# A two-block model on one core: experts with stacked rows, two linears moved, one split given to GpSimd

## The chip, the cores and the metric

The kernel runs on one core of one Trainium2 chip. The metric is the time of one execution in microseconds (us), the median of several runs. Engines: PE is TensorE, PEld its weight loads, DVE VectorE, ACT ScalarE, POOL GpSimd, SP SyncE. SyncE only issues transfers. All data is fp32; "split" means that a value is kept as a high part in the rounded type fp32r and a low part (value minus high), so that a product is made of a few fp32r matmuls.

## The reference

Two transformer blocks over 512 tokens of width 1024.

- Block 1: a mixer of windowed attention, dilated attention ("B") and latent attention ("C"), a linear out ("O") and a norm; then a mixture of 32 experts. Each token goes to 2 experts of one group of 8: `(silu(x @ w_gate[e]) * (x @ w_up[e])) @ w_down[e]`, with w_gate and w_up 1024x256 and w_down 256x1024, weighted, added up, and normed.
- Block 2, two layers: the first has the even mixer, which joins grouped-query attention (8 query, 2 key heads, "gq") and a gated memory of 4 heads of width 128 ("ml"); its linear out is "mix0". Then cross attention and a convolutional feed-forward net. The second layer has other mixers and is not touched.

The gated memory needs queries, keys, values (vm), an output gate `sigmoid(om)` (og), and a forget gate whose log-sigmoid is summed along the tokens.

## The kernel before, in words

Each engine runs one program, written out stage by stage (`tensor_program`, `scalar_program`, `vector_program`, `gpsimd_program`, `sync_program`). Engines meet by semaphores: `after(event)` waits for a named event, `end` and `meet` let all engines wait for the end of a stage. There is no planner; the order of the calls is the order of the work.

**Linears.** `plan` cuts the weights of a stage into pieces of at most 2048 columns per partition (1 MB). SyncE loads a piece into one of two raw buffers; ScalarE casts it to the high half (`scalar_split`, L405 to L410), VectorE subtracts to get the low half (`vector_split`, L412 to L415), both into one of two pairs of halves; TensorE runs three fp32r matmuls per 128x128x512 product (`tensor_linear`, L349 to L351). A piece's halves may be written once TensorE has read the piece two before. `early` pieces are split in quarters of 512 columns during the attention ahead (`scalar_early`, `vector_early`), as `follows` says.

**Experts** (`sync_expert` L1418 to `vector_experts` L1682). Each expert has a block of 64 rows in a padded list of 47 blocks (15 spare ones, for experts with more than 64 rows). Routing works out a row number for each of the 1024 token copies (`dest`, L1576). GpSimd scatters the token numbers to DRAM (`token_of_row`), reads them back, TensorE turns the list, and GpSimd then gathers the 64 rows of each expert from a DRAM copy of the tokens (L1598). Per expert: TensorE turns the rows (8 transposes), multiplies 64 stationary columns by 128x512 of gate and up weights for 8 parts of the width in fp32 (two recorded matmuls per product), turns the 64x256 hidden rows, and multiplies them by down (4 fp32 products). ScalarE applies silu and copies out, VectorE multiplies and copies out, GpSimd stores the 64 output rows to DRAM. SyncE loads gate, up and down of 1 MB each into four buffers; a buffer of gate and up is filled again when TensorE has read it. Gate and up lie in runs of 1 KB, down in runs of 4 KB. GpSimd also copies tokens over the spare blocks' output rows during routing, and at the end gathers the output rows of each token (L1791).

**Grouped queries and gated memory.** `tensor_gq` L1876 runs the linear gq, waits until the heads are normed and rotated (three blocks of 128 tokens on VectorE, one on GpSimd, `rotate_heads`), turns the heads (L675) and runs the attention of 32 steps. Then all engines meet, and `tensor_ml` L1966 runs four linears (queries, keys, vm, og), waits for the log-sigmoid of the forget gate, sums it along the tokens (40 small matmuls), broadcasts its rows (64 matmuls) and runs an attention of 32 steps. During that attention ScalarE and VectorE split the two first pieces of mix0.

Of the kernel before, what the change touches and what calls it, by code (L numbers as in the profile page):

```python
# [10 lines left out]
U32 = mybir.dt.uint32  # L11
# [223 lines left out]
N_GU = N_DOWN = 4  # L235
N_XG, AHEAD, N_YO = 5, 4, 3
# [3 lines left out]
def build(nc, I, OFF, COL, out):  # L240
    ctx = ExitStack()
    with ctx:
# [26 lines left out]
        WR_IN, X_OUT, CLEAR, LIST_IN, REST = (landing(n) for n in ("w_route", "tokens", "cleared", "listed", "rest"))  # L269
# [6 lines left out]
        for tag in ("first", "over"):  # L276
# [3 lines left out]
            lanes.append(Lane(tag, tallies, [landing(f"{tag}_gate_up{i}") for i in range(N_GU)],  # L280
# [15 lines left out]
        x = kept.tile("x", [P, NB, D])  # L296
        y = kept.tile("y", [P, NB, D])
# [4 lines left out]
        token_u = kept.tile("token_u", [ROWS, N_SLOT_BLOCKS], U32)  # L302
# [162 lines left out]
        def scalar_linear(a, stage, empty, then=None, between={}):  # L465
            for n, i, t in linear_steps(stage, then):
# [8 lines left out]
        def vector_linear(v, stage, empty, then=None, between={}):  # L475
            for n, i, t in linear_steps(stage, then):
# [4 lines left out]
                if t is not None:  # L481
                    for o in range(len(linear[stage, KV][t]["outs"])):
                        empty(v, t, o)

# [18 lines left out]
        def vector_early(v, stage, part=None):  # L503
            for q, (i, c, first, last) in enumerate(quarters(stage)):
                if part in (None, q):
# [3 lines left out]
                        *(VECTOR.up("w lo", i) if last else VECTOR.up()))  # L509

# [384 lines left out]
        plan("ml", *[task(ev, c0, 512, feats(4)) for c0 in (768, 1280)], task(ev, 1792, 512), task(ev, 2304, 512), early=2)  # L895
# [232 lines left out]

        def gpsimd_b(g):
# [3 lines left out]
            g.memset(pairs[0:HD, :, 1, :], 0.0).then_inc(*GPSIMD.up("B", "zero"))  # L1133
            end("B", "pool")
# [18 lines left out]
        def scalar_b(a):  # L1153
# [8 lines left out]
            meet(a, "B")  # L1162

        def vector_b(v):
# [11 lines left out]
            meet(v, "B")  # L1176

# [210 lines left out]
        x_dram = nc.dram_tensor("tokens", (T, D), F32, kind="Internal").ap()  # L1388
        token_of = nc.dram_tensor("token_of_row", (N_SLOT_BLOCKS * ROWS, 1), F32, kind="Internal").ap()
        y_dram = nc.dram_tensor("expert_rows", (N_SLOT_BLOCKS * ROWS, D), F32, kind="Internal").ap()  # L1390
        mem = region(w_at)
        gu_tiles = [mem.tile(f"gate_up{i}", [P, KD * 2 * D_EXPERT]) for i in range(N_GU)]
        down_tiles = [mem.tile(f"down{i}", [P, 2 * D]) for i in range(N_DOWN)]
# [17 lines left out]
        zrow = mem.tile("zrow", [N_SLOT_BLOCKS, ROWS])  # L1411
        back = mem.tile("back", [N_SLOT_BLOCKS, ROWS])
        iota = con("iota")

        def expert_source(w, e):
# [1427 lines left out]
```

## Time and profile before

| | |
|---|---|
| Median of 3 runs | 2794.93 us (2792.8 to 2795.38) |
| Profiled execution | 2791.3 us, span 2789.5 |
| PE busy | 2400.8 us, 86% |
| PEld | 1826.4 us, 65% |
| DVE | 1203.4 us, 43% |
| ACT | 892.9 us, 32% |
| POOL | 167.3 us, 6% |
| TensorE clock granted, mean | 0.922 of full |
| DMA | 293.81 MB, mean 105 GB/s |
| Chain that ended last | PE 50%, DVE 9%, ACT 4%, issue 3% |

Times within the profile are counted from the span's start. A share of busy time is a mean over stages with different limits, so each stage is read by itself: windows give the busy time of each engine in a stretch, the timeline the order of the instructions, waits who waited for whom. In the list of groups, a line L410 is the line of the helper that issued the instruction.

### The profile page before, as it was taken

What the parts mean: (1) busy time and instruction counts of PE and PEld (TensorE: products, weight loads), DVE (VectorE), ACT (ScalarE), POOL (GpSimd) and SP (SyncE); (2) the same over time, 40 slices, a digit from 0 to 9 for tenths busy, and PEclk for the clock granted to TensorE, in tenths of its full rate; (3) what the DMA queues carried; (4) which work ended last, traced back from release to release, by engine and by line L of the source; (5) the groups of instructions that cost most, each with busy time, mean ns of one, the idle gap of its engine ahead of it and who ended that gap; (6) DMA issues with size and microseconds to landing.
All of it is one profiled execution on the core that took longest, in us unless ns stands there. A gap on an engine that the chain in (4) does not pass through costs nothing.

```text
span 2789.5 us, 28812 instructions
## 1 busy us (share of the span) xinstructions
PE 2400.8 (86%) x11309; PEld 1826.4 (65%) x11309; DVE 1203.4 (43%) x2281; ACT 892.9 (32%) x1496; POOL 167.3 (6%) x154
## 2 busy tenths in 40 slices
PE   7999687499999257986988999989889588899999
PEld 5788465333333056875877888768777477788877
DVE  1325353211111356338564555334655746455533
ACT  2323242011111225223444333232443444433322
POOL 2000000211110210000000000003000000000000
PEclk8799888599999679988999999999999899999999
DMA  7320020789997310100221333223110022222321
GB/s 227 109 70 20 1 75 23 270 263 320 321 320 249 117 47 31 61 31 31 91 67 55 106 94 102 91 100 105 60 44 16 16 77 87 63 91 93 103 91 76
DMA packets 196060, 293.81 MB, mean 105 GB/s; under 512 B 16836, under 2 KB 149988, under 8 KB 195248
## 3 DMA queue, kind: packets, MB, share of 16 engines
q1 hardware_dynamic: 179824, 242.32, 27.2%
q0 software_dynamic: 16096, 49.59, 5.1%
q8 instruction: 93, 1.52, 0.2%
q14 instruction: 47, 0.38, 0.0%
HBM read 275.27 MB, written 23.93 MB: 107 GB/s over the span
## 4 chain that ended last, share of the span: by engine, by line
PE 50%; DVE 9%; ACT 4%; issue 3%; DMA 0%; POOL 0%; DVEq 0%; POOLq 0%; ACTq 0%
PE bank L349 14%; PE bank L351 14%; PE bank L350 14%; PE bank L345 6%; PE bank L533 2%; PE bank L731 1%; DVE prob_df L794 1%; ACT w_hi L501 1%; DVE prob_na L794 0%; DVE prob_ml L2068 0%; DMA rows<-expert_rows,dest 0%; DVE w_lo L508 0%; ACT w_hi L410 0%; DVE w_lo L415 0%; DVE r L1804 0%
## 5 line engine op out<-in xcount | busy, mean ns | idle before, releaser
L415 DVE TENSOR_TENSOR w_lo<-raw,w_hi 128x2048 fp32r<-128x2048 f32 (+1 forms) x107 | 244.2, 2282 | 415.9 <-ACT w_hi L410 415.9
L349 PE MATMUL bank<-hT_hi,w_hi 128*128 128x512 f32 x888 | 347.6, 391 | 1.1 <-issue 1.1
L350 PE MATMUL bank<-hT_lo,w_hi 128*128 128x512 f32 x888 | 346.9, 391 | 0.0
L351 PE MATMUL bank<-hT_hi,w_lo 128*128 128x512 f32 x888 | 346.6, 390 | 0.0
L410 ACT CAST w_hi<-raw 128x2048 fp32r<-128x2048 f32 (+1 forms) x107 | 202.6, 1893 | 416.3 <-PE bank L351 416.3
L349 PE MATMUL bank<-w_hi,hT_hi 128*128 128x512 f32 (+4 forms) x832 | 299.7, 360 | 4.7 <-DVE hT_lo L551 3.1
L351 PE MATMUL bank<-w_hi,hT_lo 128*128 128x512 f32 (+4 forms) x832 | 298.8, 359 | 0.0
L350 PE MATMUL bank<-w_lo,hT_hi 128*128 128x512 f32 (+4 forms) x832 | 298.7, 359 | 0.0
L345 PE MATMUL bank<-gate_up,xgT 128*64 128x512 f32 x512 | 228.2, 599 | 0.8 <-ACT xgT L1663 0.8
L349 PEld LDWEIGHTS bank<-hT_hi,w_hi 128*128 128x128 f32 x888 | 167.7, 189 | 37.3 <-issue 2.9
L351 PEld LDWEIGHTS bank<-hT_hi,w_lo 128*128 128x128 f32 x888 | 167.5, 189 | 35.3
L350 PEld LDWEIGHTS bank<-hT_lo,w_hi 128*128 128x128 f32 x888 | 167.6, 189 | 34.7
L349 PEld LDWEIGHTS bank<-w_hi,hT_hi 128*128 128x128 f32 x832 | 157.0, 189 | 28.1 <-DVE hT_lo L551 3.7
L351 PEld LDWEIGHTS bank<-w_hi,hT_lo 128*128 128x128 f32 x832 | 157.0, 189 | 22.7
L350 PEld LDWEIGHTS bank<-w_lo,hT_hi 128*128 128x128 f32 x832 | 157.0, 189 | 22.4
L345 PEld LDWEIGHTS bank<-gate_up,xgT 128*64 128x64 f32 x512 | 67.9, 138 | 135.3 <-issue 133.1
L349 PE MATMUL bank<-w_hi,hk_hi 128*128 128x512 f32 x352 | 139.5, 396 | 14.5 <-DVE hk_lo L2398 14.5
L350 PE MATMUL bank<-w_lo,hk_hi 128*128 128x512 f32 x352 | 139.0, 395 | 0.0
L351 PE MATMUL bank<-w_hi,hk_lo 128*128 128x512 f32 x352 | 139.0, 395 | 0.0
L345 PE MATMUL bank<-down,hidT 128*64 128x512 f32 x256 | 116.6, 598 | 0.8 <-DVE hidT L1701 0.8
L1694 DVE TENSOR_TENSOR hid<-sg,bank 64x256 f32<-64x256 f32 x32 | 13.2, 413 | 227.5 <-ACT sg L1675 227.5
L2347 ACT ACTIVATE conv<-bank,cols 128x512 f32<-128x512 f32 x88 | 68.3, 777 | 117.7 <-PE bank L351 117.7
(600 smaller groups left out, 3639.7 us busy)
## 6 DMA issues: line engine op xcount, KB each, us to landing
raw<-in_ffn_w_up SPq DMA_DIRECT2D x88, 512.0 KB, 4.7
gate_up<-in_w_gate SPq DMA_DIRECT2D x32, 1024.0 KB, 10.4
gate_up<-in_w_up SPq DMA_DIRECT2D x32, 1024.0 KB, 13.0
down<-in_w_down SPq DMA_DIRECT2D x32, 1024.0 KB, 5.6
raw<-in_ffn_w_down SPq DMA_DIRECT2D x22, 1024.0 KB, 4.9
raw<-in_ev_w_in SPq DMA_DIRECT2D x10, 1024.0 KB, 5.1
expert_rows<-yo POOLq DMA_DIRECT2D x32, 256.0 KB, 7.1
raw<-in_ca_w_kv SPq DMA_DIRECT2D x8, 1024.0 KB, 5.0
```

Source lines behind the costliest of these rows:

```text
L345: ins = pe.matmul(dst, w, m, start=(i == 0), stop=(i == len(pairs) - 1))
L349: pe.matmul(dst, w[0], m[0], start=start, stop=False)
L350: pe.matmul(dst, w[0], m[1], start=False, stop=False)
L351: return pe.matmul(dst, w[1], m[0], start=False, stop=stop)
L410: a.copy(h.hi[:, 0:n], raws[i % N_RAW][:, 0:n]).then_inc(*SCALAR.up("w hi", i))
L415: v.tensor_tensor(h.lo[:, 0:n], raws[i % N_RAW][:, 0:n], h.hi[:, 0:n].bitcast(F32), ALU.subtract).then_inc(*VECTOR.up("w lo", i))
L501: a.copy(halves_of(i).hi[:, c], raws[i % N_RAW][:, c]).then_inc(*SCALAR.up("w hi part", i, c.start))
L533: ins = pe.transpose(bank[:, b * P:(b + 1) * P], src(b, k), ident)
L731: ins = pe.transpose(bank[:, (t - t0) * P:(t - t0 + 1) * P], z.prob(j)[:, t * P:(t + 1) * P], ident)
L794: v.tensor_tensor_reduce(tile[:, at:at + n], banks.of(z.stage, "sc", i, s)[:, 0:n], bias, 1.0, first, ALU.add, ALU.max, spare).then_inc(*V ...
L1694: v.tensor_tensor(hid[j % 2][:, :], sg[:, :], z.banks.of(z.tag, "gu", j)[0:ROWS, D_EXPERT:], ALU.mult).then_inc(*z.V.up(z.tag, "hid", j))
L2347: a.activation(z.conv[i][j][:, :], banks.of(up, t, o)[:, :], ACT.Identity, bias=col(f"convb{l}", ch), scale=col(f"conv{l}_1", ch)).then_in ...
```

## The change

- Experts: gate, up and down are laid out anew on the host, so that each transfer of 1 MB has one run of 8 KB per partition. Five buffers of gate and up (`N_RING`). ScalarE and VectorE split each expert's gate and up; the low half overwrites the raw weights. The turned rows are split too and stacked: columns 0 to 63 high, 64 to 127 low. TensorE multiplies the 128 columns by the high and by the low weights; the lower 64 rows of the result are added to the upper (`gu_low`, `gsum`).
- Rows: GpSimd scatters whole rows of x into the padded list in DRAM, and SyncE loads the 64 rows of an expert from there with a plain transfer. The list and the spare output rows are cleared with zeros by GpSimd during the attention of B; ScalarE and VectorE wait for that before C's first work. SyncE, not GpSimd, stores the experts' outputs. Loads of the first experts start at the end of the linear O; those from the third on wait for the norm.
- The vm and og linears ("mv") run between the linear gq and the transposes of the heads, with the rotations and the forget gate between their pieces; the linears for queries and keys ("mq") follow the attention, with the sums and the row broadcasts between their pieces.
- The two first pieces of mix0 are split by GpSimd.

```diff
-N_GU = N_DOWN = 4
-N_XG, AHEAD, N_YO = 5, 4, 3
+N_RING, N_DOWN, N_HI, N_XG, N_YO = 5, 4, 3, 3, 3
+        def gpsimd_early(g, stage):
+            for i, c, first, last in quarters(stage):
...
+                g.tensor_copy(h.hi[:, c], raws[i % N_RAW][:, c]).then_inc(*GPSIMD.up("w hi part", i, c.start))
+                g.wait_ge(*after("w hi part", i, c.start))
+                g.tensor_tensor(h.lo[:, c], raws[i % N_RAW][:, c], h.hi[:, c].bitcast(F32), ALU.subtract).then_inc(
+                    *(GPSIMD.up("w lo", i) if last else GPSIMD.up()))
-        plan("ml", *[task(ev, c0, 512, feats(4)) for c0 in (768, 1280)], task(ev, 1792, 512), task(ev, 2304, 512), early=2)
+        plan("mv", *[task(ev, c0, 512) for c0 in (1792, 2304)], early=1)
+        plan("mq", *[task(ev, c0, 512, feats(4)) for c0 in (768, 1280)], early=2)
         def gpsimd_b(g):
...
+            g.wait_ge(*after("B", "out", 4, 3))
+            nothing = qB[HD:, 0, :].unsqueeze(1)
+            for rows_of, nb in ((x_dram, N_SLOT_BLOCKS), (y_dram[N_EXPERTS * ROWS:, :], N_OVER)):
+                g.dma_start(rows_of.rearrange("(p b) (h d) -> p (b h) d", p=HD, d=T),
+                            nothing.to_broadcast([HD, nb * D // T, T])).then_inc(*CLEAR.up("cleared"))
+            g.wait_ge(*after("cleared"))
+        def sync_experts(sp, z, expert):
...
+            for j in z.blocks:
+                gate_up_behind(j + 1)
+                rows_behind(j + 2)
+                if j + N_DOWN <= end_:
+                    e = expert(j + N_DOWN)
+                    sp.wait_ge(*after(z.tag, "down read", j))
+                    sync_down(sp, z, j + N_DOWN, e)
+                for half in range(2):
+                    sp.wait_ge(*after(z.tag, "yo", j, half))
+                sp.dma_start(y_dram[j * ROWS:(j + 1) * ROWS, :], yo[j % N_YO][:, :]).then_inc(
+                    *z.stored[j % N_YO].up(z.tag, "stored", j))
         def gpsimd_route(g):
...
             for i in range(2 * NB):
-                g.indirect_dma_start(token_of, bass.IndirectOffsetOnAxis(dest[:, i:i + 1], 0),
-                                     con("token")[:, i % NB:i % NB + 1], None).then_inc(*SCATTER[i].up("scattered", i))
+                g.indirect_dma_start(x_dram, bass.IndirectOffsetOnAxis(dest[:, i:i + 1], 0),
+                                     x[:, i % NB, :], None).then_inc(*SCATTER[i].up("scattered", i))
+        def tensor_gate_up(pe, z, j):
...
+                for k in range(nk):
+                    rows_of = xgT[j % 2][:, h * nk + k].rearrange("p a r -> p (a r)")
+                    pe.matmul(bank[:, :], rows_of, hi[:, k, :], start=(h + k == 0), stop=False)
+                    ins = pe.matmul(bank[:, :], rows_of, lo[:, k, :], start=False, stop=(h == 1 and k == nk - 1))
         def tensor_experts(pe, z):
...
             for j in z.blocks:
...
+                    tensor_gate_up(pe, z, j + 1)
+                tensor_hid(pe, z, j)
+                if j + 2 <= end_:
+                    tensor_xg(pe, z, j + 2)
+                tensor_down(pe, z, j)
         def scalar_experts(a, z):
...
             for j in z.blocks:
+                if j + 2 <= end_:
+                    scalar_halves(a, z, j + 2)
+                a.wait_ge(*after(z.tag, "hid read", j))
...
+                a.copy(hidT[j % 2][:, :], z.banks.of(z.tag, "hid", j)[:, 0:2 * ROWS]).then_inc(*z.S.up(z.tag, "hidT", j))
+                if j < end_:
+                    low_rows(j + 1)
+                if j + 2 <= end_:
+                    turned(j + 2)
+                if j < end_:
+                    silu(j + 1)
                 a.wait_ge(*after(z.tag, "y", j, 0))
...
                 a.copy(yo[j % N_YO][:, 0:512], z.banks.of(z.tag, "y", j, 0)[0:ROWS, :]).then_inc(*z.S.up(z.tag, "yo", j, 0))
         def vector_experts(v, z):
...
             for j in z.blocks:
+                if j + 2 <= end_:
+                    vector_halves(v, z, j + 2)
+                if j < end_:
+                    sums(j + 1)
+                if j + 2 <= end_:
+                    turned(j + 2)
+                if j < end_:
+                    hidden_rows(j + 1)
                 v.wait_ge(*after(z.tag, "y", j, 1))
...
         def tensor_gq(pe):
...
             tensor_linear(pe, "gq", hT, ready="r_gq")
+            tensor_linear(pe, "mv", hT)
             for b in (3, 0, 1, 2):
                 pe.wait_ge(*after("gq", "twice", b))
         def vector_gq(v):
...
+            vector_linear(v, "mv", keep, between={0: heads, 1: lambda v: rotate_heads(v, VECTOR, 1, 0), 2: forget, 3: log_forget})
         def tensor_ml(pe):
-            meet(pe, "gq")
-            tensor_linear(pe, "ml", hT)
...
+            tensor_linear(pe, "mq", hT, between={0: sums, 1: rows_of(0), 2: rows_of(1)})
-            scalar_attend(a, att_ml, soft, post, follows="mix0")
+            scalar_attend(a, att_ml, soft, post)
             gpsimd_gq(g)
+            gpsimd_early(g, "mix0")
```

## Rows read from the trace of the kernel before

**Rows 1.** Busy time by stretch: experts, rotation, memory's linears, sums, attention (us; clock; DMA share; GB/s).
```profile
700.00:800.00 100.00, 100.00 (x293) 33.72 (x292) 11.23 (x26) 12.90 (x25) 13.43 (x18) 1.00 1.03 320
1014.00:1051.00 37.00, 8.33 (x67) 8.10 (x65) 26.91 (x33) 4.62 (x13) 12.02 (x6) 0.65 0.05 19
1130.00:1217.00 87.00, 87.00 (x384) 71.81 (x383) 21.17 (x22) 20.28 (x20) 0.00 (x0) 1.00 0.22 73
1221.00:1230.00 9.00, 8.69 (x40) 8.61 (x40) 0.21 (x2) 0.00 (x0) 0.00 (x0) 0.50 0.01 2
1256.00:1322.00 66.00, 44.09 (x262) 36.59 (x262) 55.78 (x193) 23.61 (x52) 0.00 (x0) 0.87 0.09 33
```

**Rows 2.** Timeline of TensorE over one expert (start us, duration us, engine, line).
```profile
702.12 7.08 PE L345 MATMUL bank<-gate_up,xgT 128*64 128x512 f32 x16
709.13 0.71 PE L1622 MATMUL bank<-const,xg 64*128 64x64 f32 x8
...
713.61 0.64 PE L345 MATMUL bank<-gate_up,xgT 128*64 128x512 f32 x1
```

**Rows 3.** Waits of SyncE's queue, 480 to 930 us (total us, times, longest us).
```profile
SPq L1427 <- PE bank L1622: 285.3, 28, 11.9
```

**Rows 4.** Groups of instructions by line and shape (busy us, mean ns | idle before).
```profile
L415 DVE TENSOR_TENSOR w_lo<-raw,w_hi 128x2048 fp32r<-128x2048 f32 x9 | 20.6, 2292 | 48.2 <-ACT w_hi L410 48.2
...
L1689 DVE COPY yo<-bank 64x512 f32<-64x512 f32 x32 | 21.8, 683 | 108.3 <-PE bank L345 108.3
...
L1669 ACT COPY yo<-bank 64x512 f32<-64x512 f32 x32 | 18.5, 578 | 43.7 <-PE bank L345 43.7
...
L410 ACT CAST w_hi<-raw 128x2048 fp32r<-128x2048 f32 x9 | 17.2, 1909 | 56.0 <-PE bank L351 56.0
...
L1675 ACT ACTIVATE sg<-bank 64x256 f32<-64x256 f32 x32 | 12.1, 377 | 267.2 <-PE bank L345 267.2
```

**Rows 5.** DMA rate in 40 slices of 482 to 512 us.
```profile
GB/s 48 188 85 186 289 377 412 414 403 422 418 412 420 405 401 417 430 408 410 406 401 418 408 411 412 421 415 401 414 430 421 415 414 385 377 384 366 354 350 347
```

**Rows 6.** Timeline from the destinations to the first expert.
```profile
531.72 0.17 DVE L1576 CAST dest<-dest_f 128x8 uint32<-128x8 f32 x1
...
548.06 0.95 POOL L1598 DMA_INDIRECT xg<-tokens,token_u  x1 [2.99 <-DVE token_u L1578]
...
552.23 1.08 PE L1622 MATMUL bank<-const,xg 64*128 64x64 f32 x8 [5.39 <-DMA xg<-tokens,token_u]
```

**Rows 7.** Chain of waits behind the experts: eight gathers of 512 KB (start, duration).
```profile
932.30 1.01 POOL y L1791
...
933.62 9.96 DMA rows<-expert_rows,dest
```

**Rows 8.** Timeline of the rotations on VectorE, and TensorE behind them.
```profile
1029.80 1.76 DVE L1853 TENSOR_TENSOR qk<-qk,gain_gq 128x640 f32<-128x640 f32 x1
...
1046.87 0.82 DVE L1853 TENSOR_TENSOR qk<-qk,gain_gq 128x640 f32<-128x640 f32 x1
...
1051.14 6.80 PE L675 MATMUL bank<-const,twice_gq 128*128 128x128 f32 x40 [28.82 <-DVE twice_gq L1863]
```

**Rows 9.** Chain of waits behind the memory's linears: sums, then row broadcasts.
```profile
1221.14 8.71 PE bank L345 x40
...
1230.54 10.33 PE bank L345 x64
```

**Rows 10.** GpSimd's groups by line: the two steps of a split.
```profile
L425 POOL TENSOR_TENSOR w_lo<-raw,w_hi 128x2048 fp32r<-128x2048 f32 x3 | 13.7, 4578 | 0.3
...
L423 POOL CAST w_hi<-raw 128x2048 fp32r<-128x2048 f32 x3 | 5.7, 1889 | 838.5 <-PE bank L351 808.9 <-DVE x L863 29.6
```

**Rows 11.** Attention of B and first copy of C (ns min/median/max, first and last start); a GpSimd transfer.
```profile
L345 PE MATMUL bank<-kB,qB x96: 275/379/593, 205.2 to 260.3; 128*128 128x256 f32 x40, 128*128 128x128 f32 x24, 128*128 128x384 f32 x16, 128*128 128x512 f32 x16
...
L515 ACT COPY lat<-bank x2: 505/506/506, 283.0 to 287.5; 128x416 f32<-128x416 f32 x2
...
bias_copies<-bias_vectors POOLq DMA_DIRECT2D x2, 1280.0 KB, 20.1
```

More of the change, by code:

```diff
@@ L268, in build @@
         NEAR_IN, T5_IN = ([landing(f"{n}{i}") for i in range(2)] for n in ("near", "t5_"))
[L269 removed]
+        WR_IN, CLEAR = landing("w_route"), landing("cleared")
         SCATTER = [landing(f"scattered{i}") for i in range(8)]
@@ L473, in scalar_linear, with vector_linear @@
                         empty(a, t, o)
-        def vector_linear(v, stage, empty, then=None, between={}):
+                if n in behind:
+                    behind[n](a)
+        def vector_linear(v, stage, empty, then=None, between={}, behind={}):
             for n, i, t in linear_steps(stage, then):
@@ L1966, in tensor_ml @@
         def tensor_ml(pe):
-            meet(pe, "gq")
-            tensor_linear(pe, "ml", hT)
-            pe.wait_ge(*after("ml", "lf"))
-            bank = take(pe, ("ml", "sums"), ("ml", "fs"))
-            for n in range(NB):
-                for w in range(2):
-                    c0, others = (n * 2 + w) * M_HEADS, range(n) if w == 0 else range(n + 1, NB)
-                    product(pe, bank[:, c0:c0 + M_HEADS], [(con("from" if w else "upto"), lf[:, n, w, :])]
-                            + [(ones[:, :], lf[:, k, w, :]) for k in others], "ml", "sums", n, w)
@@ new lines, in rows_of, with rows @@
+            def rows_of(w):
+                def rows(pe):
+                    pe.wait_ge(*after("ml", "aa"))
+                    for h in range(M_HEADS):
+                        bank = take(pe, ("ml", "row", w, h), ("ml", "a_row", w, h))
+                        for n in range(NB):
+                            product(pe, bank[:, n * P:(n + 1) * P],
+                                    [(aa[:, n, w, h:h + 1].to_broadcast([P, P]), ident)], "ml", "row", w, h)
+                return rows
+            tensor_linear(pe, "mq", hT, between={0: sums, 1: rows_of(0), 2: rows_of(1)})
@@ L1986, in tensor_ml @@
+            for stage in ("mv", "mq"):
+                for t in range(2):
+                    for o in range(4):
+                        pe.wait_ge(*after(stage, "out", t, o))
             tensor_attend(pe, att_ml, lambda i, s: ("p", i))
@@ L2058, in vector_ml, with rows_of, rows @@
+            def rows_of(w):
+                def rows(v):
+                    for h in range(1, M_HEADS, 2):
+                        v.wait_ge(*after("ml", "row", w, h))
+                        v.tensor_copy(a_row[:, w, h, :], banks.of("ml", "row", w, h)[:, :]).then_inc(
+                            *VECTOR.up("ml", "a_row", w, h))
+                return rows
+            vector_linear(v, "mq", empty, behind={0: sums, 1: rows_of(0), 2: rows_of(1)})
             v.wait_ge(*after("ml", "a_row", 1, 2))
```

478 lines of the change are left out of this document (259 added, 219 removed).

## The prediction

> **What bounds the kernel now.** I read the busy time by stretch first, then the timeline and the waits of the stage that is changed most, then the chain of waits around the other edits. The kernel is one chain of stages, and each has a limit of its own. In the expert stage TensorE is busy all the time at full clock, and the DMA engines are as full, at 320 GB/s [rows 1]. Which of the two sets the pace is seen in one expert's turn: the gate-and-up product starts at 702.12 us, the row transposes behind it at 709.13 (7.01 us later), the next expert's product at 713.61. The turn is 11.49 us, 4.48 of them for the rest [rows 2]. The SyncE queue, which issues the weights, waits 28 times for TensorE to free a buffer [rows 3], and TensorE for no weights: TensorE sets the pace, and the DMA only just keeps up. In the grouped-query stage TensorE stands idle in front of the head transposes for 28.82 us, until VectorE has rotated the heads [rows 8]; in 1014 to 1051 us it is busy for 8.33 of 37 us [rows 1]. The gated-memory stage behind it is pure TensorE for 87 us (its four linears), then a chain of small steps at half clock, then an attention in which VectorE is the busiest engine, 55.78 of 66 us [rows 1, 9].
>
> **Experts: TensorE.** Gate-and-up was 8 fp32 products, each recorded as two matmuls, 16 per expert. Now the 64 rows and their low halves form 128 stationary columns, and the weights stream past as a high and a low half: again 16 matmuls of 512 columns, but of the split kind. The linears show its price: 384 in 87.00 us, 0.2266 each [rows 1]. So 3.63 us instead of 7.01; the other 4.48 stay (down is still fp32), and TensorE needs 8.11 us per expert.
>
> **Experts: the new work on ScalarE and VectorE.** The weights must be split: per expert two ScalarE casts of 128x2048 (1.91 each) and two VectorE subtractions (2.29 each) [rows 4]. VectorE also gets a subtraction for the low rows and an addition of the upper to the lower 64 rows of the bank, about 0.68 each, as its copy of 64x512 from a bank costs. Neither engine is full at 8 us, but the order of their programs makes a loop: ScalarE's cast for expert j+4 stands behind its copy-out of j+1, that behind its silu of j+2, that waits for VectorE's addition of j+2, that stands behind both subtractions of j+3, and those wait for the cast of j+3. One turn of it is 1.91 + 2 x 2.29 + 0.68 + 0.38 (silu) + 0.58 (copy-out) = 8.13 us [rows 4], with three changes of engine more. Those cost 0 to 0.15 us each here, so 8.1 to 8.6; I take 8.4 us for an expert, as TensorE's 8.11 lies so close that the two disturb each other. Over 32 experts: 32 x (11.49 - 8.4) = 98.9 us gone.
>
> **Experts: DMA.** An expert moves 3.146 MB of weights, 0.262 of rows in and 0.262 out; 320 GB/s for 11.49 us is the same 3.68 MB. At 8.4 us that asks for 437 GB/s. While the queue was full before the experts it ran between 347 and 430 GB/s [rows 5], first with long runs (4 KB) among the 1 KB runs of gate and up. The new layout gives each partition 8 KB in one run, which speaks for the upper end. At 415 GB/s an expert takes 8.84 us, at 347 it takes 10.6: 0.44 or 2.2 us later with each expert. Rows and stores have three buffers, so some 21 us of lateness are covered (three turns less a landing); loads are left to issue for about 27 experts. That costs nothing at 415 GB/s and 27 x 2.2 - 21 = 38 us at 347. I take 5 us, since the runs are long. All five kinds of transfer now stand in SyncE's queue, behind its waits for "gate-up read", "rows read", "down read" and the copied-out rows; each comes once in a turn in that order, so no wait holds up one due earlier. The Trainium skill (SBUF — State Buffer, section "Door 1: The DMA port swizzle") says that a transfer on 64 partitions reaches half the ports and about 218 GB/s. By it the rows and stores alone would take 2.4 us, the expert 9.8, and the stage 27 x 1.4 - 21 = 17 us more, an estimate from its figure; no row here shows such transfers alone.
>
> **Into the experts.** The destinations are known at 531.89 us. Before, the row numbers go out, come back and are turned, the first rows are fetched at 548.06, and their transposes start at 552.23, 4.2 us later [rows 6]. Now whole rows are scattered, 8 times 512 KB. Eight gathers of that size, issued from 932.30 on, have landed by 943.58, 11.3 us later [rows 7]; the scatters, issued 1 us after the destinations, would be through at 544, and SyncE's loads, at 4 us as before, at 548. That is 4 us earlier (0 to 6). The weights of experts 0 and 1 can arrive during the norm.
>
> **Clearing.** 94 runs of 2 KB from each of 64 partitions and 30 more, 16.25 MB, go out through GpSimd's queue while the dilated attention runs. They start when its first scores do, 205.2 us; ScalarE needs them at 283.0 (its first copy of the latents) [rows 11]. Cover: 78 us, that is 209 GB/s. At 347 to 430 GB/s [rows 5] they take 38 to 47 us. I book 2 us for the chance that half the partitions give half the rate; a full miss is a rival.
>
> **Grouped queries.** Two of the four gated-memory linears (192 matmuls, 43.5 us) move into TensorE's gap of 28.82 us. They start some 2.7 us into it, when the first piece is split, and VectorE must fit three more splits of 2.29 us between its rotations. While GpSimd rotates its block, VectorE's product of 128x640 takes 1.76 us, and 0.82 once GpSimd is done [rows 8]; the third piece's split falls into that time and holds TensorE up for some 2 us (0 to 10). The transposes start at 1022.3 + 2.7 + 43.5 + 2 = 1070.5 instead of 1051.1: 19.4 us later.
>
> **Gated memory.** Its linears shrink by 43.5 us. The forget gate's exponential and logarithm go under the moved linears. The sums (8.71 us) and the row broadcasts (10.33 us) move between the pieces of the two linears left [rows 9]; at full clock the sums should take half, as 1221 to 1230 us ran at 0.50 [rows 1], and the broadcasts about 7.1 us, since only their first third was slow. From the end of the linears at 1217.0 to the end of the broadcasts at 1240.9 were 23.9 us; 11.5 stay, and 1.5 us for the halves of the last keys (two copies of 0.7 from a bank) come in front. So 43.5 + 10.9 + 1 (no meeting of all engines any more) - 19.4 = 36 us gained (26 to 41).
>
> **First pieces of the linear out.** They leave ScalarE and VectorE (2 x 2.29 us of VectorE) for GpSimd: 2 x (1.89 + 4.58) = 12.9 us there [rows 10], half of it under the last linear piece and half under the start of the attention, where VectorE is the tightest. From 4.6 us gained to 7 lost, if VectorE waits for each of GpSimd's operations in that half; I take 1 us gained. The Trainium skill (SBUF — State Buffer, "Who interferes with whom") would hold up only VectorE operations with two SBUF inputs or in a two-port mode. The attention's masking step is of that kind and its product with the scores, read from a bank, is not, so by the rule about half of the 7 us.
>
> **Sum.** -98.9 + 5 - 4 + 2 - 36 - 1 = -133 us. The profiled execution took 2791.3 us (span 2789.5), 3.6 under the median of 2794.93; the sum is of its rows. On the median: 2662 us.
>
> **Rivals.**
> (a) The DMA sets the pace of the experts. For it: share 1.03 already at 320 GB/s [rows 1]. Against it: the 1 KB runs go. At 347 GB/s the cost is 38 instead of 5 us: 2695; if the rate stays at 320, 27 x 3.1 - 21 = 63: 2720. By the Trainium skill's rule on 64 partitions, named above, 17 instead of 5: 2674.
> (b) The moved linears don't fit: every split waits for a rotation, the gap stays open, and the attention starts up to 40 us later instead of 19. For it: a rotation beside GpSimd takes twice its time [rows 8]. Against it: only one of three rotations is. Time: 2682.
> (c) The product with stacked rows is no faster than the fp32 pair, as if the change did not do what it says: TensorE keeps 11.49 us per expert, all else as forecast: 2662 + 94 = 2756. Against it: 384 matmuls of that kind at 0.2266.
> (d) Slower than before: the clearing. GpSimd's queue wrote 1280 KB in 20.1 us, 65 GB/s, when it copied vectors between DRAM tensors [rows 11]. At that rate 16.25 MB take 250 us; the latents wait from 283 to 456, 173 us on the chain: 2833. It decides from 211 us (78 of cover and 133 gained), below 77 GB/s. Against it: the eight gathers, 4.19 MB in 11.3 us on the same queue, 371 GB/s [rows 7].
>
> **How the numbers follow.** Forecast 0.60 (own range 2640 to 2682), (a) 0.18, (b) 0.12, (c) 0.04, (d) 0.04, something better than the forecast's range 0.02. Eight in ten lie between 2638 and 2708: the lower end is an expert turn of 8.1 us and the upper bounds of the smaller gains, the upper end takes in most of (a) and (b). A measurement here can tell 0.2%, 5.6 us, from no change: faster 0.95, same 0.01, slower 0.04.
>
> **What would show it.** Right: expert turns of 8.2 to 8.6 us with TensorE pausing for VectorE's low halves, not for rows; the latents' first copy at 283; head transposes near 1070 less 104 of the experts; no forget-gate chain between the linears and the attention. Wrong: turns that grow longer towards the last experts (a), TensorE idle between the moved pieces (b), turns near 11.5 us (c), ScalarE idle behind the clearing (d).

## The result, and the profile after

| | before | after |
|---|---|---|
| Median of the runs | 2793.87 us (4 runs, 2792.8 to 2795.38) | 2713.81 us (4 runs, 2703.21 to 2716.88) |
| Ratio, 95% interval | | 0.9706 (0.9677 to 0.9735) |
| Profiled execution, span | 2791.3, 2789.5 us | 2703.21, 2701.4 us |

The change gains 80 us where 133 were forecast, and 2713.81 lies above the range (2638 to 2708). The profiled execution is the fastest of nine runs of this kernel (2703 to 2721 us, with the five of experiment 12); the sums below are of its rows.

Busy time by stretch, after (columns as in [rows 1]: stretch and length, the busy time of PE, PEld, DVE, ACT and POOL with the number of instructions, granted clock, DMA share, GB/s): the first and the late experts, the moved linears, the sums and what follows them, the memory's attention.

```profile
600.00:650.00 50.00, 49.99 (x207) 27.98 (x206) 41.54 (x38) 36.27 (x42) 0.00 (x0) 1.00 1.01 363
...
700.00:750.00 50.00, 42.31 (x163) 23.06 (x161) 34.23 (x30) 29.43 (x35) 0.00 (x0) 0.97 1.02 358
...
971.00:1020.00 49.00, 46.03 (x200) 37.90 (x200) 38.02 (x47) 18.44 (x27) 12.22 (x6) 0.97 0.27 86
...
1107.50:1112.50 5.00, 5.00 (x41) 4.98 (x39) 0.00 (x0) 1.90 (x1) 0.00 (x0) 0.85 0.01 3
1112.50:1116.00 3.50, 3.50 (x10) 2.82 (x11) 2.74 (x4) 0.00 (x0) 0.00 (x0) 0.50 0.00 0
...
1157.00:1229.00 72.00, 56.60 (x336) 46.07 (x336) 62.78 (x233) 25.64 (x57) 6.01 (x7) 0.88 0.05 16
```

In the experts the DMA share stays at 1.0 while TensorE falls from 50 of 50 us to 42. TensorE's timeline shows one turn of the first kind (626.65 to 634.84, 8.19 us; [rows 2] had 11.49), then one that waits for rows:

```profile
626.65 0.50 PE L1663 MATMUL bank<-gate_up_hi,xgT 128*128 128x512 f32 x1
...
630.50 0.33 PE L1649 MATMUL bank<-const,hid 64*128 64x64 f32 x2
630.67 0.66 PE L1642 MATMUL bank<-const,xg 64*128 64x64 f32 x8
631.28 3.63 PE L344 MATMUL bank<-down,hidT 128*64 128x512 f32 x8
634.84 0.50 PE L1663 MATMUL bank<-gate_up_hi,xgT 128*128 128x512 f32 x1
...
717.51 0.33 PE L1649 MATMUL bank<-const,hid 64*128 64x64 f32 x2
719.52 0.68 PE L1642 MATMUL bank<-const,xg 64*128 64x64 f32 x8 [1.68 <-DMA xg<-rows_in]
```

From 577.39 to 651.33 nine turns take 8.2 us each, as forecast; from 660.90 to 859.57 nineteen take 10.46 on average. The chain of waits (start, duration) names what the late ones hang on: one row load after another, each 25 to 29 us under way, where the work between them is 2.7 to 4.4 us.

```profile
631.45 25.13 DMA xg<-rows_in
656.58 0.14 issue
656.72 0.68 PE bank L1642 x8
657.40 1.87 PE bank L344 x4
659.27 0.03 issue
659.30 29.02 DMA xg<-rows_in
```

The expert stage is counted from the first row transposes to the end of the last down product, a turn from one expert's gate-and-up product to the next. Where the 88.1 us between the two profiled executions lie (us, from the starts and ends of the named work in both):

| Stretch | forecast | found |
|---|---|---|
| to the norm ahead of the experts, clearing included | +2 | -0.1 |
| router, to the destinations | 0 | +2.8 |
| destinations to the first row transposes | -4 | +0.7 |
| expert stage, 372.0 to 316.5 | -93.9 | -55.5 |
| experts to the norm's transposes | 0 | +1.4 |
| linears, to the memory's attention | -36 | -33.1 |
| attention, to the transposes behind it | -1 | -5.6 |
| the rest | 0 | +1.3 |

### The profile page after: what moved, and what is told of

Read it like the earlier page. It is cut to its first block, busy times and chain, and to the rows that moved or that the text cites. A ratio compares the mean times of both kernels' runs of the same rounds, so it can differ in the third digit from the quotient of the medians.

```text
span 2701.4 us, 29146 instructions
## 1 busy us (share of the span) xinstructions
PE 2312.9 (86%) x11308; PEld 1854.8 (69%) x11308; DVE 1382.4 (51%) x2367; ACT 1032.3 (38%) x1615; POOL 136.9 (5%) x102
## 4 chain that ended last, share of the span: by engine, by line
PE 57%; DVE 10%; DMA 8%; ACT 4%; issue 3%; POOL 0%; SPq 0%; DVEq 0%; POOLq 0%; ACTq 0%
PE bank L348 15%; PE bank L349 15%; PE bank L350 15%; PE bank L344 7%; DMA xg<-rows_in 7%; PE bank L548 2%; PE bank L746 1%; PE bank L1663 1%; PE bank L1664 1%; DVE prob_df L809 1%; ACT w_hi L504 1%; DVE prob_na L809 1%; DVE w_lo L414 0%; DVE prob_ml L2196 0%; ACT w_hi L409 0%
## 5 line engine op out<-in xcount | busy, mean ns | idle before, releaser
L1704 DVE TENSOR_TENSOR gate_up_lo<-gate_up,gate_up_hi 128x2048 fp32r<-128x2048 f32 x64 | 146.4, 2291 | 40.0 <-ACT gate_up_hi L1697 39.1
L1697 ACT CAST gate_up_hi<-gate_up 128x2048 fp32r<-128x2048 f32 x64 | 122.0, 1907 | 46.4 <-PE bank L1664 29.4
L344 PE MATMUL bank<-down,hidT 128*64 128x512 f32 x256 | 126.9, 642 | 0.9 <-ACT hidT L1741 0.9
L1663 PE MATMUL bank<-gate_up_hi,xgT 128*128 128x512 f32 x256 | 105.5, 412 | 4.8 <-DVE xgT L1760 4.8
## 6 DMA issues: line engine op xcount, KB each, us to landing
xg<-rows_in SPq DMA_DIRECT2D x32, 256.0 KB, 25.9
```

What stands on the lines that cost most here:

```text
L344: ins = pe.matmul(dst, w, m, start=(i == 0), stop=(i == len(pairs) - 1))
L1663: pe.matmul(bank[:, :], rows_of, hi[:, k, :], start=(h + k == 0), stop=False)
L1697: a.copy(gu_hi[(2 * j + h) % N_HI][:, :], gu_raw[j % N_RING][:, h * GU // 2:(h + 1) * GU // 2]).then_inc(*z.S.up(z.tag, "gu hi", j, h))
L1704: v.tensor_tensor(gu_lo[j % N_RING][:, c], gu_raw[j % N_RING][:, c], gu_hi[(2 * j + h) % N_HI][:, :].bitcast(F32), ALU.subtract).then_inc( ...
```

## Experiments

Theory A: transfers that touch 64 partitions are slow and hold up everything in the one queue. Theory B: rows are late by their place in the queue. Theory C: the engines set the turn. In the windows below, 700 to 750 us, the last column is GB/s and the one before it the DMA share.

**1. Rows and outputs on 128 partitions, in two groups of 64.**

```diff
-xg = [mem.tile(f"xg{i}", [ROWS, D]) ...
+xg = [mem.tile(f"xg{i}", [P, D // 2]) ...
-sp.dma_start(xg[...], x_dram[j * ROWS:(j + 1) * ROWS, :])
+sp.dma_start(xg[...], x_dram[j * ROWS:(j + 1) * ROWS, :].rearrange("r (h c) -> h r c", h=2))
```

> The changed kernel, but an expert's 64 rows are loaded as 128 half rows, one on each of 128 partitions (four transposes of 128x128 in place of eight of 64x128), and its outputs stored from 128 partitions (the second down product has the hidden rows twice among its stationary columns, so that its lower half lies on partitions 64 to 127). The bytes, the queue and the order stay. Theory A, the transfers on 64 partitions hold up the queue: alone, the weights ran at 410 to 440 GB/s and the clearing from 64 partitions at 201 to 212; 0.524 MB of rows and outputs at 206 and 3.146 MB of weights at 425 make 9.9 us for an expert, and with all of it at 425 it is 8.6. Late turns of 8.6 to 8.9 us, 400 GB/s and more in 700 to 750 us, the stage some 38 us shorter: 2676 us (2666 to 2686). Theory B, the rows are late because they stand behind some 9 MB of weights in the one queue: the order is unchanged, so turns of 10.8 us, 358 GB/s and 2714 us (2704 to 2720). Theory C, TensorE, ScalarE and VectorE set the turn: no change either, 2714 us.

Found: 2919.36 us, 4.6% slower than before. It tests none of the theories, since the new transfers are something else again. DMA share and rate, 700 to 740 us in slices of 1 us:

```profile
DMA  9999521299911589919597111116797111869979
GB/s 401 418 430 401 193 82 57 74 188 418 418 66 51 109 346 373 266 59 164 219 414 320 53 49 57 51 57 131 303 391 287 53 49 53 156 272 418 387 315 418
```

At 49 to 66 GB/s the share is 0.1 to 0.2: most of the 16 engines have nothing to do. An outer dimension of 2 in the access pattern seems to have left the transfer to a few of them; the fifth experiment gives it one flat dimension.

**2. Row loads on GpSimd's queue.**

```diff
+            for j in range(N_XG, NE):
+                sync_rows(g, FIRST, j)
...
```

> The changed kernel, but GpSimd issues the loads of the experts' rows, on its own queue; weights and outputs stay in SyncE's. Rows no longer stand behind the weights issued before them. Theory B (the rows are late by the order of the queue): rows land some 4 to 10 us after their issue in place of 26, the stalls of 18 and 14 us go, turns stay at 8.2 us to the end, 45 us less: 2669 us. Theory A (the DMA engines are full, at a rate that the 64-partition transfers lower): bytes and rate are the same, now the weights come late in place of the rows; mean turn 10.3 to 10.9 us, 2714 us (2704 to 2722).

Found: 2681.74 us, 32 less than the changed kernel; rows land 7.5 us after their issue (25.9 in the changed kernel; medians), the stage takes 292.5 us. That lies between the two theories: late turns still vary from 8.1 to 13.0 us, and the engines are still full, but at 374 GB/s. A queue of their own takes part of the loads' price away, not their lateness alone.

```profile
700.00:750.00 50.00, 44.37 (x183) 25.51 (x183) 35.24 (x33) 31.17 (x38) 2.54 (x5) 1.00 1.02 374
```

**3. No low halves of the weights** (left out: two subtractions and 8 of 16 matmuls per expert).

```diff
-                    pe.matmul(bank[:, :], rows_of, hi[:, k, :], start=(h + k == 0), stop=False)
-                    ins = pe.matmul(bank[:, :], rows_of, lo[:, k, :], start=False, stop=...)
+                    ins = pe.matmul(bank[:, :], rows_of, hi[:, k, :], start=(h + k == 0), stop=...)
```

> The changed kernel without the low halves of the gate and up weights: VectorE's two subtractions of 2.29 us per expert and 8 of the 16 matmuls are left out (so the hidden rows are less exact). All transfers stay. Theories A and B (transfers set the pace): the first turns fall from 8.2 to 6.5 us or so, the late ones become longer by as much; the stage ends within 8 us of where it did: 2714 us (2704 to 2718). Theory C (the engines set the turn): a turn is shorter by 1.8 us (TensorE) to 4.6 (VectorE) throughout, 32 x 1.8 = 58 us or more: 2656 us.

Found: 2695.96 us. The first turns fall to 7.04 us, the late ones vary from 7.7 to 13.7, the stage is 317.6 us against 316.5: theory C is out. The median lies 15 to 18 us under the changed kernel's, and under the 2704 to 2718 of theories A and B, more than the stage explains; where that comes from was not pursued. Between the two profiled executions (2699.19 and 2703.21 us) it is 4.0 us, 3.3 of them ahead of the experts.

**4. The split of the linear out back on ScalarE and VectorE.**

```diff
-            gpsimd_early(g, "mix0")
+            scalar_attend(a, att_ml, soft, post, follows="mix0")   # vector_attend likewise
```

> The changed kernel with the two first pieces of the linear out of the even mixer split by ScalarE and VectorE during the memory's attention again, as before; all else stays. My prediction gave this part 1 us gained (4.6 gained to 7 lost). The attention took 1243.06 to 1317.97 in the profile of before and 1156.87 to 1228.60 in the one after, 3.2 us less. Theory: all of these 3.2 us are this part; undone, the attention takes 75 us again and the time rises by 3: 2717 us (2712 to 2724). Rival: the 3.2 us come from the end of the linears being more even and from the clock, GpSimd's split costs as much as it gives: 2714 us, attention within 1 us of 71.7.

Found: 2715.18 us; the times can't tell 1 to 4 us, the trace can: from the attention's first product to the transposes behind it 86.97 us, against 80.85 in the changed kernel and 86.47 before. GpSimd's split gives some 6 us there, more than either theory said.

**5. Rows and outputs on 128 partitions, flat.** Partition 2r+h holds half h of row r; the outputs' halves add up in one bank.

```diff
+sp.dma_start(xg[...], x_dram[...].rearrange("r (h c) -> (r h) c", h=2))
+sp.dma_start(y_dram[...].rearrange("r (h c) -> (r h) c", h=2), yo[...])
...
```

> As the first experiment, but the 128 half rows lie in the order of DRAM: partition 2r+h holds half h of row r, so the transfer is one flat run of 128 pieces and not two groups of 64. For the outputs the hidden rows stand twice among the stationary columns with zeros between them, so that both halves of down add up in one bank of 128x512; one copy of 128x512 on ScalarE takes the place of two of 64x512. In the first experiment these transfers ran at 49 to 66 GB/s with the engines' share at 0.1 to 0.2: only some of the 16 engines had work. Theory A (transfers on 64 partitions lower the rate): rate over 400 GB/s in 700 to 750 us, late turns of 8.6 to 8.9, 2676 us (2666 to 2688). Theory B (the order in the one queue is what delays the rows): rate 358, 2714 us (2704 to 2720). If the small transfers keep to a few engines again: 2900 us.

Found: 2658.73 us, ratio to before 0.9509 (0.9492 to 0.9525). Turns of 8.4 to 8.5 us to the last expert, stage 280.2 us. Theory A holds in its mechanism (rate 423), B is out: the order in the queue is as it was. But the gain is larger than theory A forecast (2666 to 2688): weighing bytes by the two rates prices the slow transfers too low.

```profile
700.00:750.00 50.00, 49.71 (x179) 29.32 (x178) 36.63 (x30) 36.39 (x49) 0.00 (x0) 1.00 1.02 423
```

**6. Both, the fifth and the second.** 

> The flat 128 half rows and outputs, and the loads of rows on GpSimd's queue: both changes together. Theories A and B, each for a part: nothing is late any more, turns of 8.2 us or the loop's new length to the last expert, some 275 us for the stage where the second experiment took 292.5 and the changed kernel 316.5: 2670 us (2660 to 2678). If A alone is true, no faster than the kernel beside it; if B alone, no faster than the second experiment, 2682 us.

Found: 2664.06 us, no faster than the fifth alone (stage 280.3 against 280.2 us): with the rate there, the second queue gains nothing.

**7. The linears undone.**

```diff
-        plan("mv", *[task(ev, c0, 512) for c0 in (1792, 2304)], early=1)
-        plan("mq", *[task(ev, c0, 512, feats(4)) for c0 in (768, 1280)], early=2)
+        plan("ml", *[task(ev, c0, 512, feats(4)) for c0 in (768, 1280)], task(ev, 1792, 512), task(ev, 2304, 512), early=2)
...
```

> The changed kernel with the gated memory's four linears in one stage again behind the grouped queries' attention, the forget gate, sums and row broadcasts behind them, as before; the experts and GpSimd's split of the linear out stay. My term for this part was 36 us gained (26 to 41); from the end of the experts to the transposes ahead of the linear out the two profiles differ by 37.4 us. Theory: this part gives 35 to 38 us: 2750 us (2740 to 2756). Rival: some of that came from the other parts (the clock after the shorter experts, GpSimd's split): 2735 us or less.

Found: 2744.95 us, 31 to 34 over the changed kernel. From the norm's transposes to the memory's attention its trace has 257.05 us, the changed kernel's 225.27: 31.8. The time lies in the theory's range; the part is worth 31 to 34 us, a little under the 35 to 38 of its text.

**8. The weights' old layout.**

```diff
+                for a, name in enumerate(("w_gate", "w_up")):
+                    src = I[name][e, h * D // 2:(h + 1) * D // 2, :].rearrange("o (k p) n -> p (o k) n", p=P)
...
```

> The changed kernel with the expert weights in their old layout: gate and up in runs of 1 KB, down in runs of 4 KB, each half of gate and up by two transfers of 512 KB. Everything else stays. My prediction let the long runs speak for the upper end of the rate. The full queue ahead of the experts ran at 400 to 430 GB/s with the short runs and at 401 to 451 with the long ones. Theory: the layout is worth 3%, 0.24 us for an expert, some 6 us: 2720 us (2712 to 2730). Rival: short runs beside the rows cost much more: at 320 GB/s, as in the experts before, 11.5 us for an expert, 2745 us.

Found: 2710.39 us: no difference in time, though the rate is 342 instead of 358 GB/s. Beside the slow row loads the long runs, on which I had leaned, are not what counts. With weights alone in the queue they do show. DMA rate, 482 to 512 us in 40 slices, ahead of the experts, of this kernel, then of the changed one:

```profile
GB/s 382 388 385 385 385 388 382 388 382 388 384 384 386 385 385 385 386 385 386 381 429 389 416 421 421 437 415 404 421 426 432 426 404 426 98 22 0 0 0 11
```

```profile
GB/s 153 186 448 415 426 415 415 426 426 415 459 415 426 404 448 415 415 448 415 459 415 426 404 448 393 415 448 404 459 415 448 382 470 393 33 22 0 0 0 0
```

Gate and up in runs of 1 KB, which come first here, run at 381 to 388 GB/s; runs of 8 KB mostly at 404 to 459. The 400 to 430 GB/s that I compared above for the short runs are those of [rows 5], and there more than half of the bytes are GpSimd's copies of the tokens, in runs of 4 KB. Queues of the kernel before in that window (packets, MB, share):

```profile
q1 hardware_dynamic: 5183, 5.11, 52.9%
q0 software_dynamic: 1568, 6.04, 49.1%
```

The old layout beside fast row loads was not tried.

**9 and 10. Loads alone, outputs alone** (the two halves of the fifth).

> The changed kernel with only the loads of rows as flat 128 half rows; the outputs are stored from 64 partitions as in the changed kernel. The fifth experiment, with both, took 2659 us and 280 us for the expert stage, the changed kernel 2714 and 316.5. Theory A (each transfer on 64 partitions costs its own time at 206 GB/s): 0.262 MB at 206 and 3.41 at 425 make 9.3 us for an expert, in the middle between 8.6 and 9.9: 2687 us (2676 to 2698). Rival: the loads alone matter, since only they are waited for: 2659 to 2668 us.

> The complement: the outputs from 128 partitions (hidden rows twice, one bank, one copy), the loads of rows on 64 partitions as in the changed kernel. Theory A: 9.3 us for an expert again, 2687 us (2676 to 2698), and the two halves of the gain add up to the 55 us of the fifth experiment. Rival (only the loads matter): 2708 to 2716 us. Rival (the saved copy on VectorE, not the transfer, gave the gain): 2660 us.

Found: loads alone 2658.34 us (0.9513, 0.9498 to 0.9527), turns of 8.28 to 8.30, stage 274.6; outputs alone 2704.74 us, 6 to 9 under the changed kernel, stage 319.4. Practically all of the gain is the loads'; the sum by shares that I expected is wrong. In the ninth an expert's 3.67 MB still take 8.6 us at 425 GB/s, more than its turn of 8.29: an estimate of 27 x 0.35 = 9 us of lateness, which the three buffers cover. Windows of the ninth, then of the tenth:

```profile
700.00:750.00 50.00, 50.00 (x182) 27.31 (x181) 41.54 (x37) 36.49 (x44) 0.00 (x0) 1.00 1.02 425
```

```profile
700.00:750.00 50.00, 42.89 (x168) 26.65 (x167) 29.84 (x24) 30.28 (x40) 0.00 (x0) 0.93 1.02 349
```

**11. The clearing from 128 partitions** (on the fifth).

```diff
-            nothing = qB[HD:, 0, :].unsqueeze(1)
+            nothing = raws[uq % N_RAW][:, RAW - T:RAW].unsqueeze(1)    # zeros, 128 partitions
...
```

> The fifth experiment's kernel with the clearing of the two lists sent from 128 partitions (a spare end of a weight buffer, set to zero once the weights of the queries' up projection are in it, some 30 us later than the clearing starts now), the same bytes on the same queue in pieces of 2 KB as now. From 64 partitions it ran at 201 to 212 GB/s with the engines' share at 1.0. Theory A: 400 GB/s or more, over before 283 us, ScalarE's first copies of the latents 3 to 6 us earlier than at 286.4, 2656 us (2650 to 2662). Rival (writes of many pieces to DRAM are what is slow): 205 GB/s again, the latents wait until some 315 us, 2688 us.

Found: 2665.80 us, 7 more than the fifth. The rate is as theory A says, the time is not: the clearing starts some 40 us later than in the changed kernel, and the latents are first copied at 290.9 us, where the fifth experiment's profile has 288.5. By the destinations it is 7.1 us (536.0 instead of 528.9); where the rest of that comes from was not pursued. DMA rate, 195 to 300 us in 40 slices, of the changed kernel, then of this one:

```profile
GB/s 0 0 0 0 183 203 206 208 212 206 201 208 204 206 211 201 208 204 204 270 337 282 211 206 208 201 206 264 339 211 204 204 206 203 115 0 0 0 0 0
```

```profile
GB/s 0 0 0 0 6 3 0 0 0 0 6 0 0 0 0 0 28 272 6 142 412 403 409 409 409 382 304 418 421 418 424 417 418 421 417 179 6 0 0 0
```

The same bytes on the same queue at twice the rate: 403 to 424, but for two slices in which other weights arrive, against 201 to 212. In the changed kernel weights that arrive meanwhile come on top of the clearing (337, 339), so the engines could have moved more.

**12. The changed kernel again.** 

> The changed kernel unaltered, once more, for the spread of its times: four runs took 2703 to 2717 us, while before took 2793 to 2795. Theory A: the time varies with how the late rows fall among the weights, so the stage of the experts differs between profiles by some us and all else agrees within 2 us: 2714 us (2706 to 2718), stage 312 to 325.

Found: 2710.86 us (2705.75 to 2721.05), stage 320.8 in its profile, as expected. But all else doesn't agree within 2 us: of the 11.0 us between the two profiled executions 4.3 are the stage's and 5.9 lie behind it (the granted clock in 1250 to 1400 us is 0.94 against 0.99). The spread is the stage's only in part.

**13 and 14. Pieces or partitions.**

```diff
 13:
+            for h in range(2):
+                c = slice(h * D // 2, (h + 1) * D // 2)
+                sp.dma_start(xg[j % N_XG][:, c], x_dram[j * ROWS:(j + 1) * ROWS, c])
 14:
+            sp.dma_start(xg[i][0:n * ROWS, :], x_dram[j * ROWS:(j + n) * ROWS, :])   # n = 2 experts
...
```

> The changed kernel with the 64 rows of an expert loaded by two transfers, each of 64 pieces of 2 KB (one half of each row) onto the same 64 partitions. The loads alone gave all of the gain (2658 us against 2711 for the changed kernel), but there two things differed: 128 partitions for 64, and pieces of 2 KB for 4 KB. If the partitions decide: as the changed kernel, rate 356 GB/s in the late turns, 2711 us (2703 to 2720). If the size of the pieces decides: 425 GB/s, 2658 to 2670 us.

> The complement: pieces of 4 KB as in the changed kernel, on 128 partitions: the 128 rows of two experts come by one transfer of 512 KB, the second expert's on partitions 64 to 127, where TensorE turns them; up to six experts' rows are on chip in place of three. If the partitions decide: 415 GB/s or more, turns of 8.2 to 8.5, 2660 us (2654 to 2670). If the size of the pieces decides: 356 GB/s, 2711 us (2700 to 2720).

Found: 2710.86 and 2656.61 us (0.9498, 0.9476 to 0.9521). The partitions decide, the size of a piece does nothing. One thing goes with the partitions and was not told apart from them in this queue: a transfer has 64 pieces in the changed kernel and in 13, and 128 in 9 and 14. Alone, the clearing from 64 partitions was slow with thousands of pieces, so there it is not their number. Windows of the two:

```profile
700.00:750.00 50.00, 44.09 (x159) 23.56 (x157) 30.64 (x27) 28.62 (x32) 0.00 (x0) 0.91 1.02 348
```

```profile
700.00:750.00 50.00, 49.79 (x207) 27.71 (x206) 42.06 (x38) 36.26 (x42) 0.00 (x0) 1.00 1.01 424
```

Three versions (5, 9, 14) are the fastest, at 2657 to 2659 us, 2% under the changed kernel; their intervals don't tell them apart. The ninth has the smallest edit.

## Why the prediction was wrong

**The step that failed** is "Experts: DMA", the term of 5 us: "I take 5 us, since the runs are long." With the rows in the fast form the same stage takes 271.7 to 280.2 us (experiments 14, 9, 5) and with the slow form 316.5: the term is 36 to 45 us. By the table it is 43 (55.5 us gained of 98.9). I had read the rate from [rows 5], where weights and GpSimd's copies of whole tokens, nearly all of them from 128 partitions, fill the queues, and taken it over to a queue that also carries 64-row loads. Weights alone do run at 404 to 459 GB/s in the changed kernel, as I expected of the long runs, but not beside those loads. In slices of 1 us, 700 to 740 us, of the changed kernel:

```profile
GB/s 356 283 381 422 401 406 434 356 262 385 262 303 397 401 287 401 406 422 307 377 266 307 397 418 340 356 377 418 356 291 287 344 377 406 385 373 336 426 344 283
```

The dips to 262 to 307 are the mark of the loads; in experiment 9, which differs in the loads and their transposes alone, they are gone:

```profile
GB/s 451 410 418 403 459 422 403 401 455 430 410 418 412 449 408 408 455 430 414 418 459 418 395 432 438 434 414 418 430 416 436 418 422 447 418 422 434 410 401 418
```

The profile of before had a hint: 320 GB/s at a share of 1.03 [rows 1], engines full and yet a quarter under the 412 of [rows 5], at a time with 64-row transfers. It was no proof, since 320 GB/s is also just what TensorE's turn asked for, and the 1 KB runs had a part in it: in 515 to 530 us, with weights alone, that kernel ran at 344 to 355 GB/s in most slices. I put all of it down to those runs; experiment 8 says that beside the slow loads they cost nothing. Rival (a) is what happened. Its price of 38 us at 347 GB/s was about right; it was its chance, 0.18, and the reason I named against it that were wrong.

The rule of the Trainium skill that I weighed (SBUF — State Buffer, "Door 1: The DMA port swizzle": partitions 0 to 63 reach only one half of the 16 ports, as do 64 to 127) agrees with the traces where such a transfer runs alone: 201 to 212 GB/s against 403 to 424 from 128 partitions. My 17 us by its figure were too few (22 with the weights at 415 GB/s, as elsewhere in the prediction; the 9.8 us took them at 425), because in the queue a load costs more than its own slow time. At 348 to 358 GB/s an expert takes 10.3 to 10.5 us, at 425 8.6: 1.6 to 1.9 us per load, where 0.262 MB at 206 instead of 425 make 0.65. And outputs from 64 partitions, beside the weights, cost nothing that shows (425 GB/s in 9, 423 in 5, where they come from 128), though the clearing, a transfer of that direction, was slow alone. What makes a load in the queue so dear stays open.

**Experts: TensorE and the loop** held: 8.19 to 8.23 us until the rows ran late, 8.18 to 8.5 throughout after the first three in experiments 5, 9 and 14, for 8.1 to 8.6. The sign that I named, TensorE pausing for VectorE's low halves, doesn't show: TensorE was busy for 49.99 of 50 us in 600 to 650 us. Had the rows been no burden, 2662 would have been met within 5 us (2657 to 2659). Rival (c) is out.

**Into the experts** went the other way. The destinations came 2.8 us later: before, TensorE's granted clock was 1.00 in 489 to 492 us, during the router's small products, after 0.64. Whether that is the change's is not shown: the step that writes them starts at 531.7 us before and at 534.5 after, and in experiments whose steps are the same up to there at 528.9 (9 and 14) to 535.4 (13). And the scatters are through at 551.92, 16.4 us after the first, not 11.3. GpSimd's timeline (start, duration), then the chain:

```profile
535.51 1.04 POOL L1520 DMA_INDIRECT rows_in<-x,dest  x1 [123.35 <-DVE dest L1633]
536.86 3.07 POOL L1520 DMA_INDIRECT rows_in<-x,dest  x1 [0.30 <-issue]
540.23 1.85 POOL L1520 DMA_INDIRECT rows_in<-x,dest  x1 [0.30 <-issue]
```

```profile
547.46 4.46 DMA rows_in<-x,dest
552.00 3.57 DMA xg<-rows_in
```

[rows 7] gave the time from the first issue to the landing of gathers whose issues took 1 us each; here two take longer. In experiment 3 none does, and the scatters take 13.7 us; what holds up the two stays open.

**Clearing** met its term by luck. The 38 to 47 us at 347 to 430 GB/s were wrong: it ran at 201 to 212 and needed 81 us, and 78 happened to be covered. ScalarE waits for it and copies both latents at once, 286.4 instead of 283.0; by the transposes behind it 0.5 us of that is left (296.8 against 299.0, in an execution that was 2.7 us ahead when the attention began). Rival (d), 65 GB/s, is out. The first copies, and what their engines had waited for (us, times):

```profile
L530 ACT COPY lat<-bank x2: 507/509/511, 286.4 to 286.8; 128x416 f32<-128x416 f32 x2
...
  DMA rows_out<-qB: 38.6, 2
```

**Grouped queries** came out as worked: the head transposes start 20.1 us later than without the part (19.4 forecast; 147.63 and, in experiment 7, 127.52 us behind the experts' end). The "less 104" of the prediction's last paragraph is a slip: its sum makes 96 of all that lies ahead. The third piece's split falls beside GpSimd's rotation and costs 2.7 us more, as VectorE's timeline shows:

```profile
992.51 5.03 DVE L414 TENSOR_TENSOR w_lo<-raw,w_hi 128x2048 fp32r<-128x2048 f32 x1
...
1003.57 2.28 DVE L414 TENSOR_TENSOR w_lo<-raw,w_hi 128x2048 fp32r<-128x2048 f32 x1
```

Rival (b) is out. **Gated memory** gave 33.1 of 36. The broadcasts took 2 x 3.57 as forecast; the sums 5.17 us instead of 4.35, and the piece behind them began at half clock (0.50 in 1112.5 to 1116 us), which my sum had at full. In the chain:

```profile
1107.68 5.17 PE bank L344 x40
1112.85 0.63 PE bank L348
1113.49 0.43 PE bank L349
...
1126.29 3.57 PE bank L344 x32
```

**The split** gave 5.6 us (before and after), 6.1 (experiment 4) or 7.7 (experiment 7 and before), outside my bounds of 4.6 gained and 7 lost. I had counted only VectorE's 2 x 2.29 us; ScalarE is also rid of its casts (26.00 us busy in the stretch, 30.11 in experiment 4). That this is the rest was not tested. The two misses behind the experts, gated memory and the split, cancel: 38.7 us found, 37 forecast.

## What to carry to other kernels

Look at the partitions that a transfer touches, and read the rate of a mixed queue where it is mixed: a rate read where other transfers fill the queue need not hold there. A DMA share at 1.0 with a low GB/s is a finding to be explained; look for loads of 64-row tiles, and lay them flat over 128 partitions (experiment 1 shows that the form counts: in two groups of 64 it was slower by far). When two theories both fit, change one property at a time: experiments 13 and 14 settled what the ninth had left open, the size of the pieces.

## What the runs showed of the hardware

- A transfer out of SBUF, alone: 201 to 212 GB/s from 64 partitions, 403 to 424 from 128 (the clearing, 16.25 MB in 4000 packets in both; changed kernel and experiment 11).
- Loads of 64 rows between weight loads: 348 to 358 GB/s for the whole queue with the rows on 64 partitions (changed kernel, 13), 424 and 425 on 128 (14, 9).
- Weights alone: 381 to 388 GB/s in runs of 1 KB (experiment 8; mostly 344 to 355 in 515 to 530 us of the kernel before), mostly 404 to 459 in runs of 8 KB (changed kernel).
- While transfers whose outer dimension is 2 were under way, the rate fell to 49 to 66 GB/s, with the engines' share at 0.1 to 0.2 (experiment 1).
- VectorE's masking step (two inputs in SBUF) waits for GpSimd's subtraction beside it, and its product with the scores from a bank does not: the first takes 0.74, 0.85 and 1.36 us for 128x128 beside it (0.29 in the kernel before, without it), 1.56 for 128x512 and 0.69 without it; the second takes 0.29 for 128x128 beside it too. VectorE's timeline, after:

```profile
1156.76 0.74 DVE L2196 CUSTOM_DVE_ANT_0 prob_ml<-a_row,const 128x128 f32<-128x128 f32 x1
...
1157.73 0.39 DVE L2196 CUSTOM_DVE_ANT_0 prob_ml<-a_row,const 128x128 f32<-128x128 f32 x1
...
1158.62 0.85 DVE L2196 CUSTOM_DVE_ANT_0 prob_ml<-a_row,const 128x128 f32<-128x128 f32 x1
...
1159.63 0.29 DVE L2205 CUSTOM_DVE_ANT_0 prob_ml<-bank,prob_ml 128x128 f32<-128x128 f32 x1
...
1160.08 1.36 DVE L2196 CUSTOM_DVE_ANT_0 prob_ml<-a_row,const 128x128 f32<-128x128 f32 x1
...
1161.60 0.29 DVE L2205 CUSTOM_DVE_ANT_0 prob_ml<-bank,prob_ml 128x128 f32<-128x128 f32 x1
...
1162.24 1.56 DVE L2196 CUSTOM_DVE_ANT_0 prob_ml<-a_row,const 128x512 f32<-128x512 f32 x1
...
1164.88 0.69 DVE L2196 CUSTOM_DVE_ANT_0 prob_ml<-a_row,const 128x512 f32<-128x512 f32 x1
```

The subtraction that the step of 1.36 us waited for, and the same step in the kernel before:

```profile
1160.02 1.27 POOL L523 TENSOR_TENSOR w_lo<-raw,w_hi 128x512 fp32r<-128x512 f32 x1
```

```profile
1241.73 0.29 DVE L2068 CUSTOM_DVE_ANT_0 prob_ml<-a_row,const 128x128 f32<-128x128 f32 x1
```

The Trainium skill says so (SBUF — State Buffer, "Who interferes with whom"), and by it the prediction put the loss at half of 7 us. The trace agrees: with 0.29 and 0.69 us as the undisturbed times the five delayed steps lose 3.0 us.
